# Routing of five of eight row tiles inside the output projection's block, fewer steps to the slot list, nested overflow tests

## The edit

Most tiles and semaphores of the routing are allocated ahead of the projection's block. Inside that block the index tiles are made (the iotas on GpSimd, the casts on VectorE between the residuals of tiles 6 and 7), and tiles 0 to 4 are chosen, ranked and placed while tiles 6 and 7 are still on their way through the logits; tiles 5 to 7 are chosen after the last logits. `choose` holds the same steps as before, on `hi - lo` tiles. ScalarE squares tile 7 before it copies the transposed tile 6. In the routing's block the steps of both choices are merged, the row number is multiplied into R and no longer into O, and the slot matmuls wait for one signal. The overflow tests are nested, each inside the body of the one before, for 15 tiles and no longer 16. The list of overflow experts and the weights `e_w` are computed after O. The other engines' overflow loops are changed as SyncE's.

```diff
-MAX_OVER = 2 * SEQ // P
+MAX_OVER = (2 * SEQ - 1) // P
...
+        EARLY = T - 3
...
+        def ranks(pe, lo, hi):
+            rk = ps[:, 7, lo * NE:hi * NE]
+            pe.matmul(rk, before[:], Ms[:, lo:hi, :].rearrange("p t e -> p (t e)"), start=True, stop=False)
+            return pe.matmul(rk, ones[:], Mp[:, lo:hi, :].rearrange("p t e -> p (t e)"), start=False, stop=True)
+        def choose(link, lo, hi):
+            v, n = nc.vector, hi - lo
+            ts = slice(lo, hi)
+            gl_ = lgt[:, ts, 0:NG]
+            el_ = lgt[:, ts, NG:].rearrange("p t (g e) -> p t g e", g=NG)
...
+            link(v.tensor_tensor(Ms[:, ts], M[:, 0, ts], M[:, 1, ts], ALU.add))
+            if lo == 0:
+                link(v.memset(Mp[:, 0, :], 0.0))
+            for t in range(max(lo, 1), hi):
+                link(v.tensor_tensor(Mp[:, t, :], Mp[:, t - 1, :], Ms[:, t - 1, :], ALU.add))
+        def place(link, lo, hi):
+            v, n = nc.vector, hi - lo
+            ts = slice(lo, hi)
+            rk = ps[:, 7, lo * NE:hi * NE].rearrange("p (t e) -> p t e", e=NE)
+            link(v.tensor_tensor(pr32[:, :, ts], M[:, :, ts], rk.unsqueeze(1).broadcast_to([P, 2, n, NE]), ALU.mult))
+            link(v.tensor_reduce(rank[:, :, ts], pr32[:, :, ts], AX.X, ALU.add))
+            link(v.tensor_tensor(cmpr[:, :, ts], last(rank[:, :, ts], T - 1),
+                                 thr[:].unsqueeze(1).unsqueeze(1).broadcast_to([P, 2, n, T - 1]), ALU.is_ge))
+            link(v.tensor_reduce(mt[:, :, ts], cmpr[:, :, ts], AX.X, ALU.add))
+            link(v.scalar_tensor_tensor(out=slot[:, :, ts], in0=mt[:, :, ts], scalar=-float(P), in1=rank[:, :, ts],
+                                        op0=ALU.mult, op1=ALU.add))
+        def number(link, lo, hi):
+            v, n = nc.vector, hi - lo
+            ts = slice(lo, hi)
+            link(v.tensor_tensor(pr32[:, :, ts], M[:, :, ts],
+                                 io[:, 0:NE].unsqueeze(1).unsqueeze(1).broadcast_to([P, 2, n, NE]), ALU.mult))
+            link(v.tensor_reduce(ea[:, :, ts], pr32[:, :, ts], AX.X, ALU.add))
+            link(v.tensor_scalar(isov[:, :, ts], mt[:, :, ts], 0.0, None, ALU.is_gt))
...
                             transposes_h2(i * 2 + u - 1, 1 - u)
+                    pe.wait_ge(need_tot, 1)
+                    ranks(pe, 0, EARLY).then_inc(r_psum, 1)
                     logits(T - 2)
                     transposes_h2(T - 1, 1)
                     logits(T - 1)
...
-                            tile(i, u, True)
-                    for u in range(2):
-                        tile(T // 2 - 1, u, False)
+                            mean_square(i, u)
+                            high_tile(i * 2 + u + 2, u)
+                            store(i, u)
+                            take_transposed(i, u)
+                    n = T // 2 - 1
+                    mean_square(n, 0)
+                    store(n, 0)
+                    mean_square(n, 1)
+                    take_transposed(n, 0)
+                    store(n, 1)
+                    take_transposed(n, 1)
...
+                    n = T // 2 - 1
+                    tile(n, 0)
+                    take_logits(T - 4)
...
                     link(v.tensor_copy(incl[:, 0, :], before[0:NE, 0:NE]))
                     link(v.tensor_tensor(incl[:, 1, :], before[0:NE, 0:NE], ident[0:NE, 0:NE], ALU.add))
+                    residual(T - 1, 1, n + 1)
+                    take_logits(T - 3)
+                    normalise(T - 1, 1, n + 1)
+                    dve.wait_ge(lg_ready, 1 + EARLY)
+                    choose(link, 0, EARLY)
+                    dve.sem_inc(need_tot, 1)
+                    take_logits(T - 2)
+                    dve.wait_ge(r_psum, 1)
+                    place(link, 0, EARLY)
+                    number(link, 0, EARLY)
+                    take_logits(T - 1)
+                    dve.wait_ge(lg_ready, 1 + T)
+                    choose(link, EARLY, T)
...
+                    pe.wait_ge(need_tot, 2)
+                    pe.matmul(ps[0:NE, 1, 0:1], tot[:], ones[:, 0:1], start=True, stop=True).then_inc(r_psum, 1)
+                    ranks(pe, EARLY, T).then_inc(r_psum, 1)
+                    pe.wait_ge(need_off, 1)
+                    pe.matmul(ps[:, 2, 0:2 * NE], novB[:], incl[:].rearrange("p a e -> p (a e)"),
+                              start=True, stop=True).then_inc(r_psum, 1)
+                    pe.wait_ge(need_slots, 1)
+                    for n in range(2 * T):
+                        mm = pe.matmul(ps[:, 3, 0:TILES], R[:, n // T, n % T, :], O[:, n // T, n % T, :],
+                                       start=(n == 0), stop=(n == 2 * T - 1))
+                    mm.then_inc(r_psum, 1)
...
+                    link = Chain(dve, r_late)
+                    v = nc.vector
+                    v.tensor_tensor(tot[:], Mp[:, T - 1, :], Ms[:, T - 1, :], ALU.add).then_inc(need_tot, 1)
+                    link(v.tensor_tensor(cand4[:], lgt[:, :, 0:NG], last(gmax[:], NG), ALU.subtract))
+                    v.tensor_tensor(dif[:], em[:, 1, :], em[:, 0, :], ALU.subtract).then_inc(need_exp, 1)
+                    dve.wait_ge(r_psum, 2)
+                    link(v.tensor_copy(totT[:], ps[0:NE, 1, 0:1]))
+                    link(v.tensor_scalar(cmp7[:], thr[0:NE, :], totT[:, 0:1], None, ALU.is_lt))
+                    link(v.tensor_reduce(novT[:], cmp7[:], AX.X, ALU.add))
+                    v.tensor_scalar(novB[:], ones[0:NE, :], novT[:, 0:1], None, ALU.mult).then_inc(need_off, 1)
+                    dve.wait_ge(r_psum, 3)
+                    place(link, EARLY, T)
+                    number(link, EARLY, T)
+                    link(v.tensor_tensor(mt[:], mt[:], ea[:], ALU.subtract))
+                    for c in range(2):
+                        link(v.tensor_tensor(R[:, c, :, :], io[:].unsqueeze(1).broadcast_to([P, T, P]),
+                                             last(slot[:, c, :], P), ALU.is_equal))
+                        link(v.tensor_tensor(R[:, c, :, :], R[:, c, :, :], last(row1[:, c, :], P), ALU.mult))
+                    dve.wait_ge(r_psum, 4)
+                    link(v.tensor_copy(off[:].rearrange("p a e -> p (a e)"), ps[:, 2, 0:2 * NE]))
+                    link(v.tensor_tensor(pr32[:], M[:], off[:, 0:1, :].unsqueeze(1).broadcast_to([P, 2, T, NE]), ALU.mult))
+                    link(v.tensor_reduce(eb2[:], pr32[:], AX.X, ALU.add))
+                    link(v.tensor_tensor(eb2[:], eb2[:], mt[:], ALU.add))
+                    link(v.scalar_tensor_tensor(out=eb2[:], in0=eb2[:], scalar=float(NE - 1), in1=isov[:],
+                                                op0=ALU.add, op1=ALU.mult))
+                    link(v.tensor_tensor(tile_[:], ea[:], eb2[:], ALU.add))
+                    v.tensor_tensor(O[:], io[:, 0:TILES].unsqueeze(1).unsqueeze(1).broadcast_to([P, 2, T, TILES]),
+                                    last(tile_[:], TILES), ALU.is_equal).then_inc(need_slots, 1)
...
-                    rk = ps[:, 0, 0:T * NE].rearrange("p (t e) -> p t e", e=NE)
-                    for c in range(2):
-                        link(v.tensor_tensor(pr32[:], M[c][:], rk, ALU.mult))
-                        link(v.tensor_reduce(rank[:, c, :], pr32[:], AX.X, ALU.add))
-                        link(v.tensor_tensor(pr32[:], M[c][:], io[:, 0:NE].unsqueeze(1).broadcast_to([P, T, NE]),
-                                             ALU.mult))
-                        link(v.tensor_reduce(ea[:, c, :], pr32[:], AX.X, ALU.add))
-                    dve.wait_ge(r_psum, 2)
-                    link(v.tensor_copy(off[:].rearrange("p a e -> p (a e)"), ps[:, 2, 0:2 * NE]))
-                    for c in range(2):
-                        link(v.tensor_tensor(pr32[:], M[c][:], off[:, 0:1, :].broadcast_to([P, T, NE]), ALU.mult))
-                        link(v.tensor_reduce(eb2[:, c, :], pr32[:], AX.X, ALU.add))
...
-                    for c in range(2):
-                        v.tensor_tensor(R[:, c, :, :], io[:].unsqueeze(1).broadcast_to([P, T, P]),
-                                        last(slot[:, c, :], P), ALU.is_equal).then_inc(need_slots, 1)
-                        link(v.tensor_tensor(O[:, c, :, :], io[:, 0:TILES].unsqueeze(1).broadcast_to([P, T, TILES]),
-                                             last(tile_[:, c, :], TILES), ALU.is_equal))
-                        v.tensor_tensor(O[:, c, :, :], O[:, c, :, :], last(row1[:, c, :], TILES),
-                                        ALU.mult).then_inc(need_slots, 1)
...
+            def over_tiles(eng, over, tile, o=0):
+                if o < MAX_OVER:
+                    with eng.If(over > o):
+                        tile(o)
+                        over_tiles(eng, over, tile, o + 1)
...
-                    with sp.Fori(0, MAX_OVER) as o:
-                        with sp.If(o < over):
-                            sp.wait_ge(o_pe, o * 4 + 4)
-                            apart(sp)
```

(214 more changed lines are left out.)

86 lines of the change are left out of this document (11 added, 75 removed).

## The computation

```python
x = x + merged @ w_out
h = rms_norm(x, norm_ffn_gain)
# the best of 4 groups, then the best 2 of its 8 experts
g_prob = softmax(h @ w_group + b_group);  g_top, g_idx = top_k(g_prob, 1)
e_logits = (h @ w_router + b_router).reshape(t, 4, 8)
e_top, e_idx = top_k(take_along_axis(e_logits, g_idx), 2)
e_w = softmax(e_top) * g_top
for e in range(32):                       # d_expert = 256
    a = silu(h @ w_gate[e]) * (h @ w_up[e])
    y = y + gates[:, e:e+1] * (a @ w_down[e])
x = x + y
```

## Baseline

| | us |
|---|---|
| median of 3 runs | 1457.3 (1447.73 to 1462.12) |
| profiled execution | 1454.12 |
| its span | 1452.3 |
| TensorE busy | 1241.9 (86%) |
| VectorE busy | 720.1 (50%) |
| ScalarE busy | 499.2 (34%) |
| GpSimd busy | 109.9 (8%) |

### Profiler output for the unedited kernel

One profiled execution on the slowest core, in us unless ns is written; L12 is line 12 of the kernel. 1 busy time (PEld: TensorE's weight loads), 2 busy tenths in 40 slices (PEclk: granted clock), 3 DMA queues, 4 the chain that ended last, 5 costly groups with the idle time before them and its releaser, 6 DMA issues. The chain is left out here.

```text
span 1452.3 us, 15564 instructions
## 1 busy us (share of the span) xinstructions
PE 1241.9 (86%) x5968; PEld 912.1 (63%) x5968; DVE 720.1 (50%) x1087; ACT 499.2 (34%) x704; POOL 109.9 (8%) x85
## 2 busy tenths in 40 slices
PE   5999987887988798889899998994399999999940
PEld 4888765665765576656666666884366666666720
DVE  4511125454545584376322214334666777777715
ACT  4412045354322523453311104331244544545400
POOL 0000000000000000000000000000112323232300
PEclk9999998999999999899999999996599999999975
DMA  5121400101000021211234213213558889899608
GB/s 199 63 102 44 137 4 26 46 7 39 1 30 15 1 73 58 73 37 46 71 102 178 73 37 145 87 58 146 196 187 320 347 313 353 342 366 352 261 32 347
DMA packets 51910, 192.86 MB, mean 133 GB/s; under 512 B 10225, under 2 KB 14594, under 8 KB 38274
## 3 DMA queue, kind: packets, MB, share of 16 engines
q1 hardware_dynamic: 40322, 166.74, 31.4%
q0 software_dynamic: 9216, 16.80, 3.1%
q10 hardware_dynamic: 2304, 8.39, 1.5%
HBM read 175.11 MB, written 33.55 MB: 144 GB/s over the span
## 5 line engine op out<-in xcount | busy, mean ns | idle before, releaser
L1944 DVE TENSOR_TENSOR wguL<-wgu,wguH 128x2048 fp32r<-128x2048 f32 x64 | 145.8, 2283 | 3.0 <-ACT wguH L1904 3.0
L1904 ACT CAST wguH<-wgu 128x2048 fp32r<-128x2048 f32 x64 | 118.8, 1906 | 26.8 <-PEq L1533 26.8
L171 PE MATMUL ps<-hH,gwH 128*128 128x512 f32 x256 | 111.5, 436 | 10.7 <-ACT gs L201 9.5
L1739 PE MATMUL ps<-wdn,avT 128*128 128x512 f32 x256 | 117.8, 603 | 1.9 <-DVE avT L1955 1.9
L1845 PE MATMUL ps<-wguH,hgH 128*128 128x512 f32 x256 | 114.1, 446 | 4.7 <-DVE hgL L1950 4.7
L171 PE MATMUL ps<-hL,gwH 128*128 128x512 f32 x256 | 103.5, 404 | 0.0
L171 PE MATMUL ps<-hH,gwL 128*128 128x512 f32 x256 | 103.3, 404 | 0.0
L1845 PE MATMUL ps<-wguL,hgH 128*128 128x512 f32 x256 | 101.8, 398 | 0.0
L1845 PE MATMUL ps<-wguH,hgL 128*128 128x512 f32 x256 | 101.6, 397 | 0.0
L1783 POOL DMA_INDIRECT y_rows<-ys,row_id x32 | 68.8, 2150 | 245.3 <-DVE ys L1969 238.5
L1739 PEld LDWEIGHTS ps<-wdn,avT 128*128 128x128 f32 x256 | 47.1, 194 | 49.9 <-issue 47.5
(11 more groups left out here) (304 smaller groups left out, 2430.8 us busy)
## 6 DMA issues: line engine op xcount, KB each, us to landing
wgu<-in_w_gate SPq DMA_DIRECT2D x32, 1024.0 KB, 9.3
wgu<-in_w_up SPq DMA_DIRECT2D x32, 1024.0 KB, 12.6
wdn<-in_w_down SPq DMA_DIRECT2D x32, 1024.0 KB, 6.9
xin<-in_x SPq DMA_DIRECT2D x16, 512.0 KB, 3.6
gw<-in_wd SPq DMA_DIRECT2D x16, 512.0 KB, 3.9
w_raw<-in_wqk SPq DMA_DIRECT2D x6, 1024.0 KB, 4.9
wv_raw<-in_wv SPq DMA_DIRECT2D x2, 2048.0 KB, 8.4
gw<-in_wd SPq DMA_DIRECT2D x16, 256.0 KB, 4.5
```

Source lines behind the costliest of these rows:

```text
L171: mm = pe.matmul(ps[:, bank, :], w[n % 2][:, piece], h[:, k, half * HALF:(half + 1) * HALF], start=(k == 0 and m == 0), stop=(k == KD - 1 ...
L1739: mm = pe.matmul(ps[:, 5 + n, :], avT[u][:, c, :], wdn[w][:, c, n * HALF:(n + 1) * HALF], start=(c == 0), stop=(c == 1))
L1904: nc.scalar.copy(wguH[w % 2][:, :, ks, :], wgu[w][:, :, ks, :]).then_inc(wguH_ready, 1)
L1944: nc.vector.tensor_tensor(wguL[w][:, :, ks, :], wgu[w][:, :, ks, :], wguH[w % 2][:, :, ks, :].bitcast(F32), ALU.subtract).then_inc(wguL_re ...
```

## Timing with the edit

New time over old: 0.9954, so close to no change.

| | before | after |
|---|---|---|
| median of 13 runs each, us | 1453.89 (1447.03 to 1462.12) | 1446.94 (1441.36 to 1456.11) |
| ratio | | 0.9954, 95% interval 0.9935 to 0.9973 |
| profiled execution, span | 1452.3 | 1445.5 |
| granted TensorE clock over the span | 0.933 | 0.932 |

The change gains 6.9 us, 0.5%: clear of the noise, and less than half of the 15 us forecast. Two rows of part 2 of the page of after: PE busy and granted clock, 40 slices of 36.1 us.

The account below looks back on a forecast made before the run. The prediction saw two stretches with an almost idle TensorE touched, the end of the experts and the routing. Savings of 12 and 3 us summed to 15 us, so 1442 us, range 1433 to 1449.

Parts of the forecast that it names:

- the idle time between the last scatter and the first read: End of the experts: 15 us after the landing taken as 16 failed loop turns of some 0.9 us; about 12 us saved.
- The jump: End of the experts: 1 us kept for the first failed test and 1.5 us for a longer jump over the nested bodies.
- the later landing: End of the experts: the last scatter, issued at 1400.43, was taken to land 3.2 us later, near 1404.
- The routing: Routing: TensorE waits for the choice of tiles 0 to 4, last logits 5.5 us later; 3 us gained after all terms.
- Up to the totals: Routing up to the totals: setup of 4.3 us hidden, choice 5.5 instead of 8.5 us, logits 5.5 later; gain about 1 us.
- Up to the slot list: Routing through the slot matmuls: the slot list was to come about 3.5 us earlier altogether.
- the shortened steps: Between totals and slot matmuls: merged and shortened steps save about 5 us, two multiplications on R cost 2.5 us.
- the weight loads: Routing's block: loads issued some 11 us later overlap the first gather; 0.5 us taken back.
- The rival: Whole kernel slower, about 1465 us, if late weight loads delay the first experts and the jump costs the loop's time; chance 0.03.

## Review

### Why the prediction was right in direction and more than half of the gain was missing

The time, 1446.9 us, lies in the forecast range of 1433 to 1449, but the forecast was 1442, a gain of 15 us, and 6.9 us came. That the time lies in the range is luck in part: the range was laid around a kernel before of 1457.3 us, the median of three runs, and meant a gain of at least 8.3 us. In 13 runs the kernel before took 1453.9 us, and only from there does a gain of 6.9 us reach the range.

**The main cause: the nested tests bring all of the measurable gain, and they bring 6 to 7 us because only the loop's own turns, 9.7 us, could be taken away and 3.9 us came in their place.** The 3.9 us are a jump of 2.9 us over the unrolled bodies and 1.0 us by which the last scatter lands later; the gap between the last scatter and the first read of its rows fell by 5.8 us, from 18.5 to 12.7. With the nest alone the kernel took 1447.04 us against 1453.56, ratio 0.9954, the same ratio as the whole change. With the changed routing alone and the old loops it took 1453.97 us, ratio 0.9996 (0.9978 to 1.0014).

**Where it failed: the idle time between the last scatter and the first read.** The prediction took the 15 us from the landing of the last scatter to the first read as 16 turns of 0.9 us and expected 12 us back. A turn costs GpSimd 0.6 us, 9.7 us in all. The other 5.3 us are a DRAIN of GpSimd at the end of the block, 5.29 us before and 5.36 us in every kernel where a test stands in place of the loop or around it. It keeps that length when it starts while the scatter is still in the air: with GpSimd's wait for the landing taken away the DRAIN ran from 1405.8 us, the scatter landed at 1406.5, and the gap fell from 12.7 to 8.9 us. The step that missed is the division of a gap by the number of turns, where the trace shows the turns' own starts: they end at 1413.4 us, 5.5 us before the first read at 1418.9.

**The jump was sized about right, the later landing was left out.** 2.5 us were kept for the test and a longer jump, a figure for which no row of the kernel before gave a source; GpSimd takes 2.9 us. The prediction let the last scatter land as early as before; it lands after 4.2 us instead of 3.2. With one test around the old, short loop the jump took 0.5 us, the scatter landed after 3.2 us and the gap fell to 9.4 us, so both are the price of the 15 unrolled bodies on the five engines. While GpSimd jumps, from 1403.8 to 1406.7 us, the instruction queue fetches two packets, and nothing else moves. Traffic by queue, changed kernel, 1404 to 1407 us:

```profile
q14 instruction: 2, 0.02, 2.0%
```

The Trainium skill, page "Runtime: NRT & Kernel Launch", section "Instruction fetch mechanics", says that a taken branch to a target outside the window of two pages at hand forces a fetch by DMA before the engine goes on. The trace agrees for GpSimd: 2.9 us and two packets with the far target, 0.5 us and no packet with the near one. VectorE jumps over 15 bodies of its own in 0.6 us; why that is so cheap is open.

**The routing: the mechanism was right, the balance smaller.** The prediction said that TensorE would wait for the choice of tiles 0 to 4 ahead of the logits of tile 6 and that the last logits would come 5.5 us later; they came 5.3 us later, and TensorE's idle time there is 9.07 us, ended by VectorE. (All times of this stage are counted from the reciprocal with which tile 6, the last but one, is normalised.) With the matmuls that rank the rows of tiles 0 to 4 moved behind those logits, the first gather of an expert's rows came 54.7 instead of 61.1 us after it, and the time fell to a ratio of 0.9909 of the kernel before.

Up to the totals (the rows of each expert counted) 1 us was forecast and 1.1 measured. The terms named for it, 4.3 and 8.5 us before against 5.5 and 5.5 after, give 1.8, so the sum did not follow its own terms; from the last logits to the totals the changed kernel needs 6.3 us and not 5.5. Up to the slot list 3.5 us were forecast and 2.8 measured. Two more terms were mis-sized: the shortened steps and the weight loads. The shortened steps between totals and slot matmuls gave a net 1.7 us (15.2 before, 13.5 after) instead of 2.5. Two small steps of VectorE in this stretch took 1.08 and 0.75 us instead of 0.22 and 0.28, now that they run beside the MEMSETs with which GpSimd clears the buffers of the gathered rows; the first alone sets back what follows by 0.9 us, as much as is missing. No run moved the MEMSETs, but in all five traces with the changed routing both steps end within 0.1 us of the end of a MEMSET.

And the weight loads, issued when the routing's block starts and therefore 11 us later, as forecast, were still running under the first gather: it took 5.9 instead of 4.3 us from issue to TensorE, 1.6 us where 0.5 was kept. At the first sigmoid of the experts 2.2 us are left of the 3 forecast, too little to be seen in the time of the kernel.

The page "DMA: Bandwidth & Descriptors" of the Trainium skill, section "Queues, rings and completion order", says that each DMA engine takes turns between its queues packet by packet. By that, a gather shares the engines with loads in flight. The trace agrees as far as it goes: the loads' queue was busy through the window up to 1050 us, three of the six microseconds that the gather took, and the gather was 1.6 us slower. That the loads are the cause was not tried.

**The rival did not come.** A slower kernel was to come out if the late weight loads reached the first experts and the jump cost as much as the loop. From the first sigmoid to the last scatter the changed kernel needs 335.0 us and the one before 341.1, but that is no gain of the change either: with the nest alone, routing untouched, it was 336.8, and with the changed routing in other runs 337.5 to 340.5. And the two profiled executions differ the other way ahead of it: the changed kernel reaches tile 6's reciprocal 7.5 us later, though the change touches nothing ahead of the projection's block, which starts near 880 us. Most of it arises between 455 and 729 us, where the granted clock averages 0.95 of full speed before and 0.92 after; full speed is 2.4 GHz, so the engine spent more of that stretch at 1.2 GHz.

### What to carry to other kernels

Before an idle gap is divided by the turns of a loop in it, look up when the loop's last turn starts and what the engines do behind it: here 5.3 of 18.5 us belonged to the end of the block. To skip rare work, one test around a compact loop beat a nest of unrolled bodies: 0.5 against 2.9 us for the jump, and a gap of 9.4 against 12.7 us. When work is moved under another stage, place its wait on the other engine behind everything that stage still has to do: two lines moved past one tile's logits and the next one's transposes were worth 6.4 us up to the first gather. When setup is moved away from a block's start, look at what runs beside the other engine's first instructions in its stead.

### What the runs showed of the hardware

- GpSimd's DRAIN at the end of the block with the indirect DMAs lasts 5.29 to 5.36 us in all seven kernels here, counted from where it starts and not from the last landing. In its other blocks here GpSimd issues no DMA and its DRAINs are at most 0.5 us; whether the DMAs are the reason was not tried.
- A turn of a loop with a failed test costs GpSimd 0.6 us and SyncE 0.5 us. The jump over the unrolled bodies costs GpSimd 2.6 to 2.9 us and SyncE 2.6 to 2.7 us, and VectorE only 0.6 us; over a single body it costs GpSimd 0.5 us.
- Beside GpSimd's MEMSETs of 128x1024 float32 (about 1 us each) small TENSOR_SCALAR and CAST steps of VectorE, 0.17 to 0.28 us elsewhere, took 0.75 to 1.83 us, while the small TENSOR_TENSOR and TENSOR_REDUCE steps there kept their 0.15 to 0.19 us.
- Two profiled executions of nearly the same program differed by 7.5 us in a stretch that the change does not touch. Counted from a common event of the same stage, kernels with the same routing agreed within 0.03 us up to the issue of the first gather and within about 0.2 us up to the first sigmoid of the experts.
